# Group A's softmax sums spread by one float32 product and inverted on 64x512 values, with a new order of the tail

## What was changed

`turn_sum` and `share_out` are gone. `spread` now multiplies a 64-wide block of ones with the sums themselves in float32: for slots 2 and 3 the two running sums of 128x512 (two products that add up in one bank), for slots 0 and 1 the single row of sums. The result is the sum, not its reciprocal, on 64 partitions x 512. `gate_out` takes the reciprocal of these 64x512 values on VectorE and then multiplies with the gate. In TensorE's order, `spread` stands earlier; in the tail it comes after the last value products, followed by 10 and 18 products of 64x64 ones (`hold_clock`), and the last projection of the first 512 columns is finished before that of the second begins. The row products of `number` at the start change from float32 to the rounded float32 type.

```diff
--- before.py
+++ after.py
@@ -215,13 +215,13 @@
 dots keys dots*2 keys dots vals dots vals dots*2 turn_va own*2 turn_va keep_warm own turn_va*2 own*4 window own window
 turn_vb turn_b own*2 turn_b mix_b window keep_warm own window own turn_b own*2 mix_b own mix_b own turn_b mix_b own
 scan*2 own scan*6 turn_max project_b logits*3 values logits values logits values logits*2 values*2 logits values
-turn_sum logits*2 values logits values spread project_b*2 logits values scan values project_b*3 values*2 scan turn_sum
-project_b*2 spread scan*3 project_b scan*2 project_b scan*2 project_b scan project_b*2 scan*2 project_a scan project_b
-scan project_b scan project_a scan project_a project_b project_a turn_max project_lo project_a logits project_a
-logits*3 project_a*2 values project_lo logits*2 values logits values*3 logits*3 values logits values*2 logits values
-logits values logits values logits values logits values logits*2 values logits values*2 turn_sum logits values logits
-spread values*2 logits*3 values*2 logits*2 values*3 logits*2 values*2 turn_sum values*2 spread project_a*7 project_lo
-project_a project_lo
+spread logits*2 values logits values project_b*2 logits values scan values project_b*3 values*2 scan spread
+project_b*2 scan*3 project_b scan*2 project_b scan*2 project_b scan project_b*2 scan*2 project_a scan project_b scan
+project_b scan project_a scan project_a project_b project_a turn_max project_lo project_a logits project_a logits*3
+project_a*2 values project_lo logits*2 values logits values*3 logits*3 values logits values*2 logits values logits
+values logits values logits values logits values logits*2 values logits values*2 spread logits values logits values*2
+logits*3 values*2 logits*2 values*3 logits*2 values*4 spread hold_clock*2 project_a*4 project_lo project_a*4
+project_lo
 """
 VECTOR_ORDER = """
 split_x split_w*2 split_x see split_x split_wi see split_w low_ka split_w split_x low_ki low_qi*2 sum low_ka low_ki
@@ -232,10 +232,10 @@
 share_b test move count test move begin bias_b count test gate_b move count test move count test gate_b move count
 test gate_b move count share_b test move count level test move count gate_b test select move scan_max*8 count
 place_max test move count test move count test place_max move count test move count test move count test move count
-test move count test move share_a count test move level gate_a select share_a scan_max*3 gate_a scan_max*9 split_ya
-scan_max*4 place_max residual place_max low_a*2 add_a*2 low_a residual low_a*2 add_a low_a add_a low_a*2 add_a low_a
-add_a low_a add_a low_a*2 add_a low_a*2 add_a low_a join_a low_a add_a low_a*2 add_a share_a low_a add_a low_a gate_a
-low_a add_a low_a*3 add_a low_a*2 add_a*3 low_a*2 share_a join_a gate_a split_ya norm residual*2 norm
+test move count test move count test move level gate_a select scan_max*3 gate_a scan_max*9 split_ya scan_max*4
+place_max residual place_max low_a*2 add_a*2 low_a residual low_a*2 add_a low_a add_a low_a*2 add_a low_a add_a low_a
+add_a low_a*2 add_a low_a*2 add_a low_a join_a low_a add_a low_a*2 add_a low_a add_a low_a gate_a low_a add_a low_a*3
+add_a low_a*2 add_a*3 low_a*2 join_a gate_a split_ya norm residual*2 norm
 """
 
 
@@ -307,13 +307,12 @@
         rstd = sb(ctx, "rstd", [P, 1], F32)
         with ExitStack() as first:
             limit = sb(first, "limit", [P, PAIRS], F32)
-            ones_row = sb(first, "ones_row", [1, P], F32)
+            ones_row = sb(first, "ones_row", [1, P], F32R)
             halves = sb(first, "halves", [P, HD], F32)
             wi_raw = sb(first, "wi_raw", [P, KT, IH], F32)
             wi_hi = sb(first, "wi_hi", [P, KT, IH], F32R)
             wi_lo = sb(first, "wi_lo", [P, KT, IH], F32R)
         out_a = sb(ctx, "out_a", [HD + 1, H * CH], F32)
-        share_t = sb(ctx, "share_t", [P, 4], F32)
         share_gate = sb(ctx, "share_gate", [HD, H * CH], F32)
         with ExitStack() as first:
             wi_rows = sb(first, "wi_rows", [IH, OWN], F32)
@@ -338,7 +337,7 @@
         with ExitStack() as second:
             key16_1 = sb(second, "key16_1", [P, NK[1]], I16)
             with ExitStack() as first:
-                numbers = sb(first, "numbers", [1, L], F32)
+                numbers = sb(first, "numbers", [1, L], F32R)
             dist_1 = sb(second, "dist_1", [P, NK[1]], F32)
         gains = sb(ctx, "gains", [P, D], F32)
         x_row = sb(ctx, "x_row", [P, PAIRS, D], F32)
@@ -370,7 +369,6 @@
             prob = sb(second, "prob", [P, 3, 512], F32)
             prob_hi = sb(second, "prob_hi", [P, 4, 512], F32R)
             prob_lo = sb(second, "prob_lo", [P, 4, 512], F32R)
-            shares = sb(second, "shares", [P, 4, P], F32)
             yb_lo = sb(second, "yb_lo", [P, 4, OWN], F32R)
         with ExitStack() as last:
             rest = sb(last, "rest", [P, X_SLOTS * 2 * KT * XC + 5 * D], F32)
@@ -481,8 +479,6 @@
         a_added = [sem("a_added_dve"), sem("a_added_pool")]
         a_left = sem("a_left")
         a_joined = sem("a_joined")
-        a_turned_sum = sem("a_turned_sum")
-        a_share_t = sem("a_share_t")
         a_share = sem("a_share")
         a_spread = sem("a_spread")
         a_share_gate = sem("a_share_gate")
@@ -612,14 +608,14 @@
             g = nc.gpsimd
             g.memset(values_mix[:, :, 2 * HD:2 * HD + 1].bitcast(F32), 1.0).then_inc(set_ok, 1)
             g.memset(ones[:, :], 1.0).then_inc(set_ok, 1)
-            g.memset(ones_row[:, :], 1.0).then_inc(set_ok, 1)
+            g.memset(ones_row[:, :].bitcast(F32), 1.0).then_inc(set_ok, 1)
             g.memset(row_top[:, :], 0.0).then_inc(set_ok, 1)
             g.memset(minus_half[:, :], -0.5).then_inc(set_ok, 1)
             g.memset(few_below[:, :], NK[0] - 2.0 * TOPK + 1.0).then_inc(set_ok, 1)
 
             def constants(i):
                 if i == 0:
-                    pool.dma_start(numbers[:, :], c_numbers).then_inc(const_in[1], 16)
+                    pool.dma_start(numbers[:, :], c_numbers.bitcast(F32R)).then_inc(const_in[1], 16)
                     pool.dma_start(limit[:, :], c_limit).then_inc(const_in[1], 16)
                     for dst, src in ((ident[:, :], c_ident), (halves[:, :], c_halves), (heads[:, :, :], c_heads), (minus_sink[:, :], sink)):
                         pool.dma_start(dst, src).then_inc(const_in[0], 16)
@@ -937,6 +933,14 @@
             def keep_warm():
                 pe.wait_ge(sum_step, 2 * N_DOTS)
                 warm(7)
+
+            def hold_clock(n):
+
+                pe.wait_ge(a_gated, SLOTS - 1)
+                pe.wait_ge(a_low[0], lows_before(SLOTS, 0)[0])
+                pe.wait_ge(a_added[0], adds_before(SLOTS, 0)[0])
+                for _ in range(n):
+                    pe.matmul(psum[0:HD, 0, 0:HD], ones[:, :], ones[:, :], start=True, stop=True)
 
             def keys(c):
                 pe.wait_ge(*x_split(c))
@@ -1159,7 +1163,7 @@
                     last = pe.matmul(o, hi, p_lo, start=False, stop=(kt == end))
                 last.then_inc(a_used, 1)
 
-            def turn_sum(s):
+            def spread(s):
 
                 pe.wait_ge(set_ok, 6)
                 pe.wait_ge(va_lo_ok, GROUPS)
@@ -1172,18 +1176,9 @@
                     pe.wait_ge(a_added[1], pool_steps(s + 1, 0))
                 else:
                     pe.wait_ge(a_left, s + 1)
-                for t in range(4):
-                    cols = slice(P * t, P * t + P)
-                    parts = [(prob_sum[:, s % 2, i, cols], ones[:, 0:1]) for i in range(2)] if s in SUMMED else \
-                        [(out_a[HD:HD + 1, cols], ones[HD:HD + 1, 0:1])]
-                    last = products(psum[:, spread_bank(s), t:t + 1], parts)
-                last.then_inc(a_turned_sum, 1)
-
-            def spread(s):
-
-                pe.wait_ge(a_share, s + 1)
-                pe.matmul(psum[0:HD, spread_bank(s), :], ones[:, :], shares[:, :, :].rearrange("p t q -> p (t q)"),
-                          start=True, stop=True).then_inc(a_spread, 1)
+                parts = [(ones[:, :], prob_sum[:, s % 2, i, :]) for i in range(2)] if s in SUMMED else \
+                    [(ones[HD:HD + 1, :], out_a[HD:HD + 1, :])]
+                products(psum[0:HD, spread_bank(s), :], parts).then_inc(a_spread, 1)
 
             def project(p, m, k, y, w, **flags):
                 rows, cols = slice(P * p, P * p + P), slice(512 * m, 512 * m + 512)
@@ -1214,11 +1209,12 @@
 
             run(TENSOR_ORDER, {
                 "number": (number, ONCE), "warm_up": (warm_up, ONCE * N_X), "keep_warm": (keep_warm, ONCE * N_TILES),
+                "hold_clock": (hold_clock, [(10,), (18,)]),
                 "keys": (keys, each(NXC)), "vals": (vals, each(NXC)), "own": (own, each(QI, N_TILES)), "weigh": (weigh, ONCE),
                 "turn_wi": (turn_wi, ONCE), "dots": (dots, each(N_DOTS)), "turn_va": (turn_va, each(GROUPS)),
                 "turn_vb": (turn_vb, ONCE), "window": (window, each(SLOTS)), "turn_b": (turn_b, each(SLOTS)),
```

(37 more changed lines are left out.)

## What the kernel has to compute

```python
proj = jnp.einsum('bld,dc->blc', x, w_in)          # x (1, 2048, 1024)
qa, ka, va, ga, qi, ki, wi, qb, kb, vb, gb = jnp.split(proj, offsets, axis=-1)
# group A, 8 heads of 64, one shared key/value head, for each block of 128 queries:
score = jnp.einsum('bqh,bqhs->bqs', w_blk * idx_scale, jax.nn.relu(dots))
_, idx = lax.top_k(score, k_top)                    # 256 of the visible keys
logits = jnp.einsum('bqhd,bqkd->bqhk', q_blk, k_sel) * attn_scale - slopes * dist
p = jax.nn.softmax(logits, axis=-1)
ya = jnp.einsum('bqhk,bqkd->bqhd', p, v_sel)
# group B: the same over a window of 128 keys, with sinks -> yb
y = jnp.concatenate([ya * jax.nn.silu(ga), yb * jax.nn.silu(gb)], axis=-1)
out = layer_norm(ALPHA * x + jnp.einsum('blc,cd->bld', y, w_out), ln_g, ln_b)
```

## Where the time went without the edit

| | |
|---|---|
| median of 3 runs | 336.5 us (335.28 to 341.17) |
| profiled execution | 335.65 us, span of its slowest core (core 6) 333.9 us |
| spans of the 8 cores | 319.9 to 333.9 us |
| VectorE (DVE) busy | 279.0 us, 84% |
| TensorE (PE) busy | 278.2 us, 83% |
| ScalarE (ACT) busy | 187.4 us, 56% |
| GpSimd (POOL) busy | 157.6 us, 47% |
| chain that ended last | DVE 38%, PE 30%, ACT 17%, DMA 6%, issue 5% |

### Profiler output for the unedited kernel

How to read it: one execution, slowest core, us unless ns; L and a number is a source line. 1 busy time by engine, 2 the same in 40 slices (tenths; PEclk the granted TensorE clock), 3 DMA queues, 4 the chain that set the end, 5 groups by cost and what they waited for, 6 DMA issues and landing times.

```text
span 333.9 us, 4580 instructions; the slowest of 8 cores (319.9 to 333.9 us)
## 1 busy us (share of the span) xinstructions
PE 278.2 (83%) x1636; PEld 222.3 (67%) x1636; DVE 279.0 (84%) x421; ACT 187.4 (56%) x362; POOL 157.6 (47%) x117
## 2 busy tenths in 40 slices
PE   8999999797988786897556968879479999998790
PEld 8599898786878785787545835446236766665470
DVE  0459948876999999999998899999988988888466
ACT  1457675499999766899996404634000058956000
POOL 4006695270225765495612257982670017758011
PEclk9779999799999997999796997999778999999558
DMA  7999777400599899957600199202560000000011
GB/s 190 261 323 299 252 214 247 121 1 1 141 227 334 253 317 207 325 154 237 203 2 0 32 328 325 72 1 62 145 234 0 0 2 0 0 1 3 0 63 63
DMA packets 12598, 47.08 MB, mean 141 GB/s; under 512 B 2544, under 2 KB 2560, under 8 KB 10912
## 3 DMA queue, kind: packets, MB, share of 16 engines
q1 hardware_dynamic: 7936, 29.12, 28.2%
q0 software_dynamic: 4640, 17.68, 18.7%
HBM read 46.00 MB, written 1.05 MB: 141 GB/s over the span
## 4 chain that ended last, share of the span: by engine, by line
DVE 38%; PE 30%; ACT 17%; DMA 6%; issue 5%; POOL 1%; SPq 1%; POOLq 0%; DVEq 0%; ACTq 0%
DVE mask L1329 14%; PE psum L917 11%; DMA x_lo_whole<-x_parts 6%; ACT mask L836 6%; PE psum L1190 6%; DVE w_lo L1241 3%; DVE x_lo L1250 3%; PE psum L1150 2%; PE psum L1152 2%; PE psum L1126 2%; PE psum L1127 2%; DVE score L1298 2%; PE psum L1128 2%; DVE score L1357 2%; ACT tests L839 2%
## 5 line engine op out<-in xcount | busy, mean ns | idle before, releaser
L1329 DVE TENSOR_SCALAR_CACHE_REDUCE mask<-key,level 128x2048 bf16<-128x2048 int16 (+1 forms) x32 | 75.0, 2344 | 0.9
L917 PE MATMUL psum<-xw_hi,w_hi 128*128 128x256 f32 (+1 forms) x112 | 35.5, 317 | 3.0 <-DVE kb_lo L1368 1.0
L836 ACT ACTIVATE mask<-key,level 128x1024 bf16<-128x1024 int16 (+1 forms) x32 | 36.7, 1146 | 0.6
L917 PE MATMUL psum<-xw_lo,w_hi 128*128 128x256 f32 (+1 forms) x112 | 34.5, 308 | 0.0
L917 PE MATMUL psum<-xw_hi,w_lo 128*128 128x256 f32 (+1 forms) x112 | 34.4, 307 | 0.0
L873 ACT ACTIVATE prob_hi<-psum 128x512 fp32r<-128x512 f32 x28 | 16.7, 598 | 28.4 <-PE psum L1128 24.8
L637 POOL TENSOR_TENSOR w_lo<-w_lo_whole,w_hi 128x1024 fp32r<-128x1024 f32 x12 | 28.5, 2386 | 5.6 <-DMA w_hi<-w_tiles 5.6
L1250 DVE TENSOR_TENSOR x_lo<-x_lo_whole,x_hi 128x2048 fp32r<-128x2048 f32 x5 | 13.4, 2684 | 15.4 <-ACT x_hi L714 15.4
L917 PEld LDWEIGHTS psum<-xw_hi,w_hi 128*128 128x128 f32 x112 | 22.7, 202 | 5.1 <-issue 3.2
L1127 PE MATMUL psum<-qa_mix,ka_mix 128*128 128x512 f32 x40 | 24.1, 602 | 0.0
L714 ACT ACTIVATE x_hi<-x_lo_whole 128x2048 fp32r<-128x2048 f32 x8 | 15.3, 1912 | 14.2 <-DMA x_lo_whole<-x_parts 14.2
(11 more groups left out here) (218 smaller groups left out, 887.6 us busy)
## 6 DMA issues: line engine op xcount, KB each, us to landing
x_lo_whole<-x_parts SPq DMA_DIRECT2D x8, 1024.0 KB, 7.4
w_lo_whole<-w_tiles SPq DMA_DIRECT2D x14, 512.0 KB, 7.0
w_hi<-w_tiles POOLq DMA_DIRECT2D x12, 512.0 KB, 7.0
wo_hi<-w_out POOLq DMA_DIRECT2D x8, 512.0 KB, 6.5
late_w_lo_whole<-w_tiles SPq DMA_DIRECT2D x6, 512.0 KB, 6.4
late_w_hi<-w_tiles POOLq DMA_DIRECT2D x6, 512.0 KB, 7.5
wo_lo_begin_whole<-w_out SPq DMA_DIRECT2D x6, 512.0 KB, 10.1
xw_lo_whole<-x_windows SPq DMA_DIRECT2D x2, 1024.0 KB, 12.7
```

The lines of the kernel that those rows point to most:

```text
L836: nc.scalar.activation(mask[:, columns(0)], keys, ACT.Sign, scale=-1.0, bias=u, accum_out=tests[:, 0, 0:1]).then_inc(counted[0], 1)
L917: last = pe.matmul(o, a, b, start=(n == 0), stop=(n == len(triples) - 1))
L1329: v.tensor_scalar(mask[:, columns(1)], keys, u, None, ALU.is_ge, ALU.add, accum_out=tests[:, 0, 1:2]).then_inc(counted[1], 1)
```

## Forecast, written ahead of the run

Bounds: VectorE up to about 245 us, TensorE and VectorE together in the scans and slot 3's softmax, a chain through both in the tail. +2.2 + 0 + 1.5 - 1 = +2.7, so 339 us, 331.5 to 346 in eight of ten.

## On the chip

Slower: a run takes 2.5% more time than it did.

The changed kernel took 344.8 us (median of 4 runs, 342.65 to 346.58) beside 337.96 us for the kernel before (4 runs): a ratio of 1.0246, 95% interval 1.0187 to 1.0305. The ratio leaves out the executions in a second, slower state, in which some cores show a lower clock, and so it is not the quotient of the two medians.

What follows compares the result with a forecast made beforehand.

Steps and rivals of the forecast that it cites:

- +2.2 us at slot 0: Slot 0, VectorE is the chain: a reciprocal of 3.4 replaces one of 0.18 and a diagonal of 1.02, +2.2 us.
- 0 at slot 1: Slot 1: VectorE pays as much, but TensorE's late spread of 1.97 and the wait behind it leave the chain, about 0.
- +1.5 at slot 2: Slot 2, in slot 3's softmax: 2.5 us more in one block uses up VectorE's slack and stalls TensorE, +1.5 us.
- -1 in the tail: Tail: the turning of 2.80 goes, gated output about 2 us later, projection gains some 2 and feeds the residual earlier; about -1.
- The forecast's own way to slower: VectorE pays 2.5 us or more at all four slots, tail clock low, fillers delay projection: about 347 us; slower by over 2%: 0.17.
- The price of the reciprocal: VectorE's new 64x512 reciprocal, which no row has: taken as 3.4 us, between an estimate of 3.9 and a floor.
- a floor of 0.7: Lower bound for the 64x512 reciprocal: one ordinary VectorE pass, about 0.7 us; the kernel would then take about 329.
- the other 1.8 us as slack: Slot 3's softmax: VectorE busy 11.59 of 13.40 us, so slack of 1.8, which 2.5 us more uses up.
- its two parts: Tail: gated output about 2 us later than at 317.69; projection gains some 2, its first half feeding the residual earlier.
- The two products of the sums: Tail spread: two float32 products instead of one, some 2 us each at a clock of 0.55, before 3.4 of reciprocal.
- about 3 were forecast: Tail projection, 7.28 us: gains some 2 if fillers bring the clock back, and its first half feeds the residual earlier.

## Afterwards

### Why the prediction was wrong

**Main cause.** The changed kernel is 2.46% slower because of its four reciprocals of 64x512 on VectorE, 3.35 us each. With copies of the same shape in their place, 0.68 us each, and all else as changed (so without the division), the kernel took 335.87 us beside 336.31 for the kernel before (ratio 1.0009, 0.997 to 1.0048). The reciprocal of slot 2 alone, in the middle of slot 3's softmax, is over half of it: with only this one replaced by a copy the ratio fell from 1.0246 to 1.0106.

**The forecast.** It was 339 us, no change beyond 2%, from +2.2 us at slot 0, 0 at slot 1, +1.5 at slot 2 and -1 in the tail. Measured by stages, on the median of eight cores, these are +2.8, +0.2, +4.7 and +0.3: 8.0 us in place of 2.7. Slot 2 is 3.2 us of the difference, and the tail 1.3. The forecast's own way to slower, 347 us, lay nearer to what was measured: VectorE's full price at slots 2 and 3 came true of it, the low clock in the tail did not.

**The price of the reciprocal was right, in part by luck.** 3.4 us were taken, 3.35 measured. The rows, above all a reciprocal of 128x4 that took 177 ns, gave an estimate of 3.9 and a floor of 0.7; the 3.4 between them was chosen without a stated reason.

**The step that failed: slot 2.** The prediction saw VectorE busy for 11.59 of 13.40 us in slot 3's softmax and took the other 1.8 us as slack. It foresaw that 2.5 us of new work in one block would stall TensorE, and charged 1.5 us for both. The stage from the first to the last low part of slots 2 and 3 grew by 4.7 us (39.2 to 43.9). For the reciprocal as it stood, in one block, no slack absorbed anything:

- VectorE's work cost its full price. With TensorE's clock held up by filler products, the stage of slots 2 and 3 took 42.6 us with the reciprocal; with a copy it took 39.9. The difference, 2.7 us, is the difference of VectorE's busy time (35.98 and 33.31). In the trace of the changed kernel's slowest core VectorE's waits in this stage end with ScalarE's exponentials (8.5 us in ten waits), some of ScalarE's with TensorE's logits (3.8 us in three), and TensorE's with VectorE's low parts (5.6 us in two). So an idle moment of VectorE here is a link of a chain that runs through VectorE itself; that this is why none of it was free is read from these waits and was not tested by itself.
- The stop cost TensorE its clock, which the prediction had for the tail and not here. The gating of slot 2 held VectorE for 5.9 us, TensorE stood still for 4.16, and its clock stood at 0.50 (1.2 GHz) for some 3 us on seven cores and for some 6 on the slowest. Filler products in the gap kept the clock at 1.00 and brought 1.3 us of the stage back on the median core; the slowest core had lost 2.4 (45.0 against 42.6). The Trainium skill, TensorE: Matmul & The Clock Gate (Part 1: The HAM clock gate), says that TensorE's clock is gated down to half by how busy it has been recently; the numbers of this stretch agree.
- 2.7 and 1.3 make the 4.0 us by which a copy in place of slot 2's reciprocal shortened the stage. The other 0.7 us (39.9 with the copy, 39.2 before) were not taken apart.

**Cutting the block did not cure it.** With the same reciprocal in four pieces between slot 3's later low parts, the stop of TensorE moved to the end of the softmax (5.23 us), the low clock fell into the tail, and the kernel took 345.66 us. With the pieces ahead of slot 2's gating a stop of 2.60 us remained, the stage took 43.2 us in place of 43.9, and the kernel 342.07. On the one core where the clock stayed at 1.00 in that kernel the stage took 42.0, against 42.6 with the reciprocal whole and the clock held up. So where the work stands gave back some 0.6 us of its 2.7, and the amount counts more than the length of one instruction. The kernel with the later pieces also paid 2 us for multiplications that ran beside GpSimd, so it is no pure test.

**The tail: -1 forecast, +0.3 measured.** The signs of its two parts were right. The gated output came later (+1.1 us, forecast about +2), with a reciprocal that is worth 2.7 us there: from the last low part to the gated output it took 4.8 us with copies, 6.4 before and 7.5 with reciprocals. The two products of the sums were forecast at some 2 us each, at a clock of 0.55; they took 1.87 us together, at a clock of 1.00. The stretch of the projection, from the last gated output to the last residual, came out shorter by 0.8 us on the median core, where about 3 were forecast. The forecast was read from the slowest core, where this stretch took 8.8 us before, at a clock of 0.57 during the projection; the median core took 7.3. On that core the two stretches together went from 16.5 to 15.0 us, by -1.5, which is near the forecast; so the step that failed in the tail is that one core stood for eight. The 28 filler products of the changed kernel did hold the clock on most cores: without them the stretch took 7.8 us in place of 6.4 on the median core, but with them the clock still fell on two cores of eight (7.5 us).

**Slots 0 and 1.** At slot 0, +2.8 us against +2.2 forecast. This stage scatters by up to 3 us from core to core (140.5 to 143.7), of which slower multiplications behind the reciprocal (0.68 to 1.53 us) are a part; with copies it still took 1.7 us more than before, and that was not taken apart. At slot 1 the stretch grew by 0.2, where 0 was forecast: that the reciprocal's price and the product that left the chain balance fits this, and no run separated the two.

### What to carry to other kernels

Price a reciprocal by its elements per partition: turning 512 sums onto 128 partitions x 4 made it 0.18 us, and taking it on 512 columns 3.35 us, more than the products that it saved (2.80 us in the tail). Do not count on idle time of an engine inside a loop in which three engines wait for one another: here 2.67 us of added work in one burst cost 2.7 us, and in pieces placed ahead some 2.1. A stop that drops TensorE's clock costs once more behind it, here 1.3 to 2.4 us. To see which of the two is at work, replace the suspect by a cheap instruction of the same shape, and, apart from that, fill TensorE's gap with products of zeros.

### What the hardware showed beyond what was expected

**A reciprocal costs about five times a plain pass per column.** 64x512 took 3.346 us and 64x128 0.94, so 6.27 ns for a column (2.406 us over 384). A copy of the same 64x512 took 0.68 us, at most 1.3 ns a column. The Trainium skill, VectorE: DVE Perf Modes (Walkthrough: the 8-slice pipeline in each mode), says that reciprocal runs as an iterated divide with a repeat count of 8, and gives VectorE 0.96 GHz. If that were eight cycles a column, 512 columns would take 4.3 us, an estimate from that page; the trace has 6.27 ns, six cycles at 0.96 GHz, and the measurement decides.

**A multiplication from SBUF was slowed beside GpSimd.** In the kernel before, the product with the gate read the reciprocals from PSUM and took 0.67 to 0.68 us in all 32 cases (four slots, eight cores). In the changed kernel both its inputs lie in SBUF, and at slots 0 and 1 it took from 0.68 to 2.24 us. The changed kernel's slowest core at slot 1:

```profile
248.46 4.64 POOL L633 TENSOR_TENSOR wo_lo_end<-wo_lo_end_whole,wo_hi 128x1024 fp32r<-128x1024 f32 x2
251.41 2.24 DVE L1486 TENSOR_TENSOR share_gate<-share_gate,gate_a 64x512 f32<-64x512 f32 x1
```

GpSimd's subtractions run up to 253.1 us, through most of the slow multiplication. No run separated this cause; the kernel before shows the same on its `yt` multiplications at slot 1 (a pair took 0.85 us on two cores and up to 3.8 on the others).
